# Samples' third normalized ahead of the hand-over, and the spatial stage between the value tiles

**Profile.** How to read it: one execution, slowest core, us unless ns; L and a number is a source line. 1 busy time by engine, 2 the same in 40 slices (tenths; PEclk the granted TensorE clock), 3 DMA queues, 4 the chain that set the end, 5 groups by cost and what they waited for, 6 DMA issues and landing times. The chain is left out here.

```text
span 2865.4 us, 43918 instructions
## 1 busy us (share of the span) xinstructions
PE 2788.2 (97%) x17385; PEld 2706.1 (94%) x17385; DVE 1421.8 (50%) x3004; ACT 843.6 (29%) x1370; POOL 112.1 (4%) x176
## 2 busy tenths in 40 slices
PE   7899999999999898999999999999899999999998
PEld 5899999999999798999999999999899999999998
DVE  5644554554444736346446435634864444444445
ACT  5422222222212522343343244244521111111114
POOL 0000000000001200000000000000300000000002
PEclk9999999999999999999999999999999999999999
DMA  7232232322210205122121221211111111111111
GB/s 241 89 103 70 92 102 88 102 88 73 88 45 15 60 16 152 43 67 87 50 67 56 68 64 59 79 60 63 56 45 44 44 44 44 44 44 44 44 44 63
DMA packets 171135, 196.77 MB, mean 69 GB/s; under 512 B 9196, under 2 KB 160008, under 8 KB 170965
## 3 DMA queue, kind: packets, MB, share of 16 engines
q1 hardware_dynamic: 170578, 194.98, 21.0%
q10 hardware_dynamic: 342, 0.15, 0.0%
q0 software_dynamic: 96, 0.00, 0.0%
HBM read 174.65 MB, written 18.89 MB: 68 GB/s over the span
## 5 line engine op out<-in xcount | busy, mean ns | idle before, releaser
L680 DVE SCALAR_TENSOR_TENSOR xT<-ps,gate_p,xT 128x384 f32<-128x384 f32 (+1 forms) x624 | 346.2, 570 | 106.3 <-PE ps L1089 97.3
L1240 PE MATMUL ps<-hhi,mw_hi 128*128 128x384 f32 (+1 forms) x1152 | 382.7, 332 | 7.5 <-DVE mw_lo L2052 7.5
L974 DVE TENSOR_TENSOR hf<-st,ps 128x384 f32<-128x384 f32 x132 | 70.3, 532 | 643.7 <-PE ps L1110 642.8
L1241 PE MATMUL ps<-hlo,mw_hi 128*128 128x384 f32 (+1 forms) x1152 | 378.0, 328 | 0.0
L1242 PE MATMUL ps<-hhi,mw_lo 128*128 128x384 f32 (+1 forms) x1152 | 377.7, 328 | 0.0
L1108 PE MATMUL ps<-hhi,wa_hi 128*128 128x384 f32 (+1 forms) x1040 | 343.8, 331 | 6.7 <-DVE wa_lo L964 5.2
L1087 PE MATMUL ps<-g_hi,wo_hi 128*128 128x384 f32 (+1 forms) x1056 | 346.1, 328 | 0.0
L1089 PE MATMUL ps<-g_hi,wo_lo 128*128 128x384 f32 (+1 forms) x1056 | 345.6, 327 | 0.0
L1088 PE MATMUL ps<-g_lo,wo_hi 128*128 128x384 f32 (+1 forms) x1056 | 344.9, 327 | 0.0
L1109 PE MATMUL ps<-hlo,wa_hi 128*128 128x384 f32 (+1 forms) x1040 | 341.9, 329 | 0.0
L1110 PE MATMUL ps<-hhi,wa_lo 128*128 128x384 f32 (+1 forms) x1040 | 341.6, 328 | 0.0
(11 more groups left out here) (344 smaller groups left out, 5040.6 us busy)
## 6 DMA issues: line engine op xcount, KB each, us to landing
mw_raw<-in_w_in SPq DMA_DIRECT2D x32, 1024.0 KB, 5.6
ada_raw<-in_w_ada SPq DMA_DIRECT2D x28, 1024.0 KB, 5.1
wa_raw<-in_w_ffn_in SPq DMA_DIRECT2D x22, 1024.0 KB, 5.1
wb_raw<-in_w_ffn_in SPq DMA_DIRECT2D x22, 1024.0 KB, 5.3
wo_raw<-in_w_ffn_out SPq DMA_DIRECT2D x22, 1024.0 KB, 4.9
ada_first<-in_w_ada SPq DMA_DIRECT2D x8, 1024.0 KB, 13.7
ada_raw<-in_w_ada_final SPq DMA_DIRECT2D x8, 1024.0 KB, 5.8
cs<-in_state_mlstm_C SPq DMA_DIRECT2D x32, 256.0 KB, 2.8
```

Of the source, the lines that this page charges most:

```text
L680: ins = dve.scalar_tensor_tensor(out=xT[:, m, t0:t0 + wp], in0=ps[:, bank, 0:wp], scalar=gate_p[:, m:m + 1], in1=xT[:, m, t0:t0 + wp], op0 ...
L974: dve.tensor_tensor(M["hf"][:, t0:t0 + w], M["st"][:, t0:t0 + w], ps[:, up_bank("b", b, i, n), 0:w], ALU.mult).then_inc(C["hidden"].sem, 1)
L1240: pe.matmul(out, wh, xh, start=(j == 0), stop=False)
L1241: pe.matmul(out, wh, xl, start=False, stop=False)
```

**Old kernel.**

| What | us |
|---|---|
| Median of three runs | 2874.8 |
| Lowest and highest | 2868.28 and 2875.46 |
| Profiled execution, own time | 2867.34 |
| Span of the profiled execution | 2865.4 |
| TensorE busy | 2788.2 (97%) |
| VectorE busy | 1421.8 (50%) |
| ScalarE busy | 843.6 (29%) |

**Computes.**

```python
def rmsnorm(x, g):
    y = x * lax.rsqrt(jnp.mean(x * x, axis=-1, keepdims=True) + EPS)
    return y * g
def modulate(h, shift, scale):
    return h * (1 + scale[:, None, :]) + shift[:, None, :]
...
x = x + 0.5 * gt1[:, None] * swiglu(h, w_ffn1_in[l], w_ffn1_out[l])
h = modulate(rmsnorm(x, g_mix[l]), sh2, sc2)
# token_mixer
z = h @ w_in
v = layernorm(jax.nn.gelu(z[..., GMLP_W:2 * GMLP_W]), ln_g, ln_b)
y_a = gmlp_spatial(u, v, ws, bs)      # per 128 tokens: tril(ws) @ v + bias, times u
...
gif = z[..., s0:s0 + 2 * H] + b_gates # input and forget gates, 8 columns
```

**Change tried.** The next norm becomes a class of its own (`NextNorm`) whose steps are called from the first net's last pass. That pass now finishes the samples' third (third 2) before the other two. The means are taken with token columns, the root and its inverse on nine small columns, and the inverse is spread back through a diagonal tile. The gates' weights and the first value pair's are loaded and split during the last pass. Value tiles go in the order 6, 7, 8, 0 to 5. The gate rows are turned during the third value pair. In the fourth pair, each tile is scaled, mixed and evicted some tiles behind its value product, and the first head's weights are split there too. Gates, values, spatial stage and heads run in the same block as the first net. The diff, cut to its core:

```diff
+        class NextNorm(Norm):
+            THIRDS = (2, 0, 1)
+            SUMS, SPREAD = (7, 7, 6), (6, 7, 6)
+            SAMPLES = KT + 1
+            OUT_ORDER = [(m, 0) for m in range(3)] + [(m, 2) for m in range(KT)] + [(m, 0) for m in range(3, KT)] + [(m, 1) for m in range(KT)]
...
+            def inverse(self, dve, i):
+                c = slice(3 * self.THIRDS[i], 3 * self.THIRDS[i] + 3)
+                dve.wait_ge(*self.rms_done(i + 1))
+                dve.reciprocal(inv_t[:, c], rms_t[:, c]).then_inc(*dve_steps.one())
...
+                for t, a in self.tiles(i):
+                    ins = dve.tensor_scalar(diag[:, t % 3, :], ident[:, :], inv_t[:, t:t + 1], float(D), ALU.mult, ALU.mult)
...
+            def out_tensor(self, pe, u):
+                if u == 13:
+                    self.sums(pe, 0)
+                if u == 16:
+                    self.spread(pe, 0)
+                if u == 18:
+                    self.sums(pe, 1)
+                if u == 22:
+                    self.spread(pe, 1)
...
+            def out_vector(self, dve, u):
+                if u == 0:
+                    self.factors(dve)
+                if u == 14:
+                    self.inverse(dve, 0)
+                if u == 18:
+                    dve.wait_ge(*self.spread_done(1))
+                if 18 <= u < 22:
+                    self.turn(dve, 2 * (u - 18))
+                    self.turn(dve, 2 * (u - 18) + 1)
+                if u == 20:
+                    self.inverse(dve, 1)
+                if 19 <= u < 23:
+                    self.low(dve, 2 * (u - 19))
+                    self.low(dve, 2 * (u - 19) + 1)
...
                     for p in range(4):
-                        for t in range(NTT):
-                            if p == 0 and t % 3 == 0:
-                                gate(t // 3)
...
+                        for t, tile in enumerate(TILES):
+                            if (p, t) == (0, 2):
+                                norm.sums(pe, 2)
+                                gate(0)
+                            if (p, t) == (0, 3):
+                                norm.spread(pe, 2)
+                                gate(1)
+                            if (p, t) == (0, 6):
+                                gate(2)
+                            if (p, t) == (0, 0):
+                                pe.wait_ge(*norm.lo_done(KT))
...
+                            if p == 3 and t >= MIX_BEHIND:
+                                if t == MIX_BEHIND:
+                                    pe.wait_ge(*tok_done(NTT))
+                                    pe.wait_ge(*bias_done(2))
+                                self.spatial.mix(pe, t - MIX_BEHIND)
+                    for i in range(NTT - MIX_BEHIND, NTT):
+                        self.spatial.mix(pe, i)
+                    self.heads.tensor(pe)
...
+                def vector(self, dve, i):
+                    if i >= 1:
+                        self.scale(dve, i - 1)
+                    if i >= KEEP_BEHIND:
+                        self.keep(dve, i - KEEP_BEHIND)
+                    if i in (7, 8):
+                        self.split_low(dve, i - 7)
```

More of the change, by code:

```diff
@@ new lines, in samples, with __init__, third, nth @@
+                dve.wait_ge(*self.hi_done(self.SAMPLES))
+                dve.wait_ge(*self.t_done(self.SAMPLES))
+                dve.tensor_tensor(hlo[:, :, SEQ:T], tsf, hhi[:, :, SEQ:T].bitcast(F32), ALU.subtract).then_inc(self.lo_done.sem, 1)
+        class NextNorm(Norm):
[3 more added lines that the diff above has]
+            OUT_ORDER = [(m, 0) for m in range(3)] + [(m, 2) for m in range(KT)] + [(m, 0) for m in range(3, KT)] + [(m, 1) for m in range(KT)]
+            ADDED = (9, 14, 21)
+            def __init__(self, g_at, shift, scale, gate, factor, at):
+                Norm.__init__(self, g_at, shift, scale, gate, factor)
+                self.ring = ar.put(f"turned_{g_at}", [P, RINGS, 384], at=at)
+                self.inverse_done, self.spread_done = (Later(c, 0) for c in (norm_inverse, norm_spread))
+                norm_inverse.base += 3
+                norm_spread.base += 3
+            def third(self, j):
+                i, k = divmod(j, KT)
+                return self.THIRDS[i], k
+            def nth(self, j):
+                return j + 1 + (j >= KT)
+            def tiles(self, i):
+                n = self.THIRDS[i]
+                return [(3 * n + c, 128 * (3 * n + c) if 3 * n + c < 8 else T - P) for c in range(3)]
+            def sums(self, pe, i):
+                pe.wait_ge(*self.sq.added(self.ADDED[i]))
+                if i == 1:
+                    pe.wait_ge(*self.rms_done(1))
+                if i == 2:
+                    pe.wait_ge(*self.t_done(self.SAMPLES))
+                for t, a in self.tiles(i):
+                    ins = pe.matmul(ps[:, self.SUMS[i], t:t + 1], rr[:, a:a + P], mean[:, 0:1], start=True, stop=True)
+                ins.then_inc(self.mean_done.sem, 1)
+            def load_root(self, act):
+                act.activation(root_ready[:, :], eps_col[:, :], ACT.Sqrt)
+            def root(self, act, i):
+                c = slice(3 * self.THIRDS[i], 3 * self.THIRDS[i] + 3)
+                act.wait_ge(*self.mean_done(i + 1))
+                act.activation(rms_t[:, c], ps[:, self.SUMS[i], c], ACT.Sqrt, bias=eps_col[:, 0:1]).then_inc(self.rms_done.sem, 1)
+            def inverse(self, dve, i):
+                c = slice(3 * self.THIRDS[i], 3 * self.THIRDS[i] + 3)
+                dve.wait_ge(*self.rms_done(i + 1))
+                dve.reciprocal(inv_t[:, c], rms_t[:, c]).then_inc(*dve_steps.one())
+                if i:
+                    dve.wait_ge(*self.spread_done(i))
+                dve.wait_ge(*dve_steps.now())
+                for t, a in self.tiles(i):
+                    ins = dve.tensor_scalar(diag[:, t % 3, :], ident[:, :], inv_t[:, t:t + 1], float(D), ALU.mult, ALU.mult)
+                    if t % 3 < 2:
+                        ins.then_inc(*dve_steps.one())
+                ins.then_inc(self.inverse_done.sem, 1)
+            def spread(self, pe, i):
+                pe.wait_ge(*self.inverse_done(i + 1))
+                for t, a in self.tiles(i):
+                    r, w = (slice(64, P), 64) if t == 8 else (slice(0, P), P)
+                    c = 128 * (t % 3)
+                    ins = pe.matmul(ps[:, self.SPREAD[i], c:c + w], mean[r, :], diag[r, t % 3, r], start=True, stop=True)
+                ins.then_inc(self.spread_done.sem, 1)
+            def factor_of(self, n, a, w):
+                return ps[:, self.SPREAD[self.THIRDS.index(n)], a:a + w]
+            def out_tensor(self, pe, u):
[7 more added lines that the diff above has]
+                    self.spread(pe, 1)
+            def out_scalar(self, act, u):
+                if u == 13:
+                    self.root(act, 0)
+                if u == 18:
+                    self.root(act, 1)
+                if 18 <= u < 22:
+                    self.high(act, 2 * (u - 18))
+                    self.high(act, 2 * (u - 18) + 1)
+            def out_vector(self, dve, u):
[3 more added lines that the diff above has]
+                    self.inverse(dve, 0)
+                if u == 18:
+                    dve.wait_ge(*self.spread_done(1))
+                if 18 <= u < 22:
+                    self.turn(dve, 2 * (u - 18))
[5 more added lines that the diff above has]
+                    self.low(dve, 2 * (u - 19) + 1)
+            def rest(self, dve):
+                self.samples(dve)
+                for i in (1, 2):
+                    dve.wait_ge(*self.spread_done(i + 1))
+                    for k in range(KT):
+                        self.turn(dve, i * KT + k)
+                        if i == 1 and k == 4:
+                            self.inverse(dve, 2)
+                        if k >= 2:
+                            self.low(dve, i * KT + k - 2)
+                    self.low(dve, i * KT + KT - 2)
+                    self.low(dve, i * KT + KT - 1)
@@ L912, in body @@
                                 high(b, 3)
+                            if to and last and n < 2:
+                                to.high(act, n)
                         if ada_too:
@@ L1008, in lead_up, with up @@
                         norm.gates(dve)
[L1010 removed]
+                    def up(b, ada_too, last):
                         if lead and first(b):
@@ L1039, in up @@
                                 ada_keep(dve, group(b, 2))
+                            if to and last and n < 2:
+                                to.low(dve, n)
                     def body(b, ada_too, last):
-                        up(b, ada_too)
-                        for u, (m, n) in enumerate(final.order if final and last else OUT_ORDER):
+                        up(b, ada_too, last)
+                        for u, (m, n) in enumerate(LAST_ORDER if last else OUT_ORDER):
                             if final and last and u == 19:
@@ L1050, in body @@
```

(120 more changed lines are left out.)

530 lines of the change are left out of this document (271 added, 259 removed).

**Outcome.** New time over old: 0.9908, so faster.

The changed kernel takes 2845.01 us (median of 4 runs, 2843.04 to 2849.56) against 2871.71 us for the kernel before (4 runs beside it, 2868.28 to 2875.46): a ratio of 0.9908, 95% interval 0.9896 to 0.992, or some 27 us less. The profiled executions have spans of 2865.4 and 2841.3 us, 24.1 us apart; that of the changed kernel is the shortest of its four (up to 2847.8 us).

A forecast was written before the change was run, and what follows sets the result against it. TensorE was taken to bound the kernel almost everywhere, waiting around the change. Net gains of 8 (first hand-over), 3 (value pairs) and 11 us (spatial stage) made 22 us off 2874.8, about 2852 us, range 2840 to 2865.

The forecast's parts named there:

- The first hand-over: From the first net's block end to the gate products: 14 us go, 5 to 6 us of waiting return, 8 net.
- The value pairs: Value products waiting for ScalarE: gate logarithms and exponentials no longer wait on each other, so 3 us of 3.4 go.
- The spatial stage: Mixing up to the first head: 13 us of waits and low clock go, 2.5 return at the last scaling, 11 net.
- The heads: The four heads after the spatial stage: the forecast sum had no term for gains inside them.
- The rival named beforehand: VectorE delays freeing accumulator banks, late mixed stores delay the head's first evictions: 35 us, 2888 us; chance of slower 0.03.

**Why the prediction was right in the sum and wrong in its parts.**

The main cause of the 24.1 us between the two traces is that TensorE waits less: 28.6 us of waits around the change became 11.5, and 4.9 us of waits in the heads vanished, 22.0 us in all. Counted the other way, TensorE's idle time fell by 21.2 us and its busy time by 2.9 (2788.2 to 2785.3), with a mean granted clock of 0.993 where it was 0.990. The forecast was 22 us off 2874.8, to 2852 us, in a range of 2840 to 2865; measured were 2845.0 us, and 2871.7 for the kernel before, 26.7 us apart. Time and direction came out, but two of the terms did not, and they made up for each other.

**The first hand-over, forecast as 14 us gone (11.4 of waits and 2.5 of slowed products), 5 to 6 back, 8 net.** The size held, its parts only roughly. The waits of the hand-over fell from 13.6 us (8.0, 3.4, 1.3 and 0.9) to 4.7 us (2.8, 1.6 and 0.3), 8.9 net, of which 2.2 us are the two small waits that the forecast did not name. VectorE set most of the returning waits, as forecast: 2.8 us are for its diagonal tiles, and behind the 1.6 us the first value product starts 0.1 us after VectorE's last low part of the samples' third ends; VectorE was busy 18.49 of 20 us there. Of the 2.5 us of slowed products less came: up to the turning of the spatial weights, in the third value pair, TensorE's busy time fell by 1.2 us (991.1 to 989.9). With the samples' third moved behind the last output unit, and all else kept, the kernel took 2852.61 us, 7.6 us more, though the intervals of the two ratios just overlap (0.9912 to 0.9945, and 0.9896 to 0.992); the waits were 8.8 us instead of 4.7. So the early third is worth about 4 us of waits. The granted clock over the 20 us around the hand-over was 0.66 instead of 0.91 there, but two other executions that keep the early third had 0.74, so its part in slow products is not shown.

**The value pairs, forecast as 3 us.** This held: the 3.4 us wait for ScalarE, which was busy with the exponentials, is gone, and 0.5 us of a wait for weights stands there now. Before, ScalarE itself sat idle for 3.69 and 1.35 us between the three exponentials, waiting for VectorE's rows; now they follow one another.

**The spatial stage, forecast as 13 us gone, 2.5 back, 11 net.** This step failed. Waits of 11.6 us went (7.5, 2.0, 1.7 and 0.4), as forecast, but 6.3 us came back, so 5.3 net; the stretch up to the first head product is 5.1 us shorter. The 1.5 us of low clock went too, but behind the first head product: in the 5 us from there the granted clock rose from 0.65 to 0.97, and 1.35 us of the heads' gain remain when their waits are taken out. In front of it nothing was gained from the clock: TensorE is busy there for 71.1 us where it was 70.9, and the changed kernel's granted clock was 0.83 from 1060 to 1070 us and from 1090 to 1100 us. In all the stage gave some 6.6 us instead of 11. Two of the returning waits were priced wrong.

- The last tile's scaling, which I had priced by the queue in front of it, cost 4.8 us and not 2.5, because two operations of GpSimd on the sample values ran at the same time and held VectorE up: a scaling of 0.76 us took 2.82 and a weight split of 1.21 us took 2.14. With these two operations cut to 32 of their 1024 columns, which leaves out the rest of that output, the wait fell to 1.87 us, below what I had forecast.
- A wait of 1.1 us for ScalarE's copy of the turned states was not seen.

The reason given for the term is not borne out either. I argued that evictions fit between the value tiles, so that interleaving pays. With all mixing products behind the last value tile, the kernel took 2842.76 us, no more than the changed kernel's 2845.0, and reached the first head product 73.2 us after the turning of the spatial weights, 4.2 us sooner. The interleaving in the change's name thus brings nothing that the times show. What can remain as the reason is what that run still has: tiles scaled one by one as they come, the gate rows turned earlier, and no barrier in front of the mixing and the heads; none of these was tried alone. The early weight split is not shown to be needed: put behind the last eviction it traded the 4.8 us wait for a 5.3 us one, and the first head product came no later; the stretch behind it took 929.7 us instead of 927.3, and what the place costs in time stays open.

**The heads, forecast as no gain.** This step failed by omission: the sum had no term for the few lines that put the first sample state's preparation behind the copy of the first chunk's state. In the kernel before, TensorE waits 1.2 us on average in each of four heads for that copy, 4.9 us in all. These lines alone, put into the kernel before, gave 2865.66 against 2871.35 us (ratio 0.998, 0.9969 to 0.9991), and removed all four waits. With the 1.35 us of clock, the stretch of the heads is shorter by 6.25 us, more than the stretch of the spatial stage with its 5.14.

So the 22 us came close by luck: the 4.9 us that the forecast left out in the heads stood in for some 4.4 us that the spatial stage fell short. The rival named beforehand, VectorE holding up the accumulator banks and the late stores holding up the head, for a price of 35 us that was worked out from no row, was not seen: TensorE has no wait of that kind in the trace, apart from 2.8 us for the diagonal tiles that VectorE made late.

**What to carry to other kernels.**

Price every hunk of a diff by its own wait in the trace, however small it is beside the rest: here a reordering of three lines gave about a fifth of the gain. When work is moved next to other work, look at what the other engines do at that moment, and not only at the queue of the engine itself. And when a change has a mechanism in its name, undo that alone before crediting it: the interleaving brought nothing measurable, and the early third beside it about 4 us of waits.

**What the runs showed of the hardware.**

In these traces GpSimd and VectorE held each other up, and only in some forms. VectorE's scaling of 128x1024 numbers from SBUF (0.76 us elsewhere) took 2.82 us beside a GpSimd addition of two SBUF tiles, and 2.83 us beside a GpSimd product in the kernel with the mixing last; in both it ended 0.55 to 0.57 us after GpSimd's operation did. A weight split with two SBUF inputs took 2.14 instead of 1.21 us. With GpSimd's operations cut to 32 columns, scaling and split took 0.81 and 1.22 us at the same place. Evictions from PSUM beside the same GpSimd product took their usual 2.15 us for eight. GpSimd's addition was held up too: 3.20 us, where it took 2.35 beside evictions alone in the kernel before. The profile books the blocked time as VectorE's busy time, so it shows as a long instruction and not as idle time.

The Trainium skill, page "SBUF — State Buffer", section "Who interferes with whom", says that a VectorE instruction with two SBUF inputs, or one in a two-port mode such as `tensor_scalar` can enter, competes for a shared pair of ports with a GpSimd instruction that reads SBUF, that whoever comes first holds it for its whole instruction, and that a VectorE instruction with at most one SBUF input outside those modes does not compete. This trace agrees: the blocked scaling finished 0.55 us after GpSimd's addition ended.

The granted clock differed between executions of nearly the same work. From 1060 to 1070 us it was 0.83 in the changed kernel and 1.00 in the one with GpSimd cut short, after the same 1.1 us wait in both. From the start to the turning of the spatial weights the same two kernels do the same work, and TensorE was busy for 989.9 us in the one and 994.7 in the other. With the heads' order alone changed, the part behind the heads was 4.2 us longer than in the kernel before, 3.2 of them in the final norm, where the granted clock over 10 us was 0.67 instead of 1.00. Differences of a few microseconds between two spans are therefore read from the waits and the marks, and from medians.
